# Decay rows of a gated DeltaNet fetched by transfers, and four changes of order around the attention of a two-layer fp32 model

## The chip, the cores and the metric

The kernel runs on one NeuronCore of a Trainium2 chip. The metric is the device time of one execution, in microseconds (us). The engines are TensorE (PE: matmuls and transposes, each with a weight load), VectorE (DVE), ScalarE (ACT), GpSimd (POOL) and SyncE (SP, which only issues transfers). POOL has a transfer queue of its own, beside SP's. A bank is one of eight PSUM tiles of 128 x 512 fp32.

## The reference, cut to what matters

512 tokens of width 1024 go through two layers. Each layer mixes tokens, then routes every token to 2 of 32 experts (in 4 groups), then adds a gated embedding. Layer 0 mixes with a gated DeltaNet of 8 heads, layer 1 with a dilated attention whose keys and values come from the state after layer 0.

```python
g = jnp.cumsum(g, axis=-1)                                  # per chunk and head, from g_log
decay = jnp.exp(jnp.where(causal, g[..., :, None] - g[..., None, :], -jnp.inf))
a = jnp.where(strict, beta[..., :, None] * kk * decay, 0.0) + jnp.eye(DN_CHUNK)
sol = lax.linalg.triangular_solve(a, rhs, left_side=True, lower=True, unit_diagonal=True)
attn = jnp.einsum('bhnid,bhnjd->bhnij', q, k) * decay
q_g = q * jnp.exp(g)[..., None]
...
q = (xn @ w_q).reshape(b, s, N_ATT_GROUPS, KV_PER_GROUP, Q_REP, HEAD_DIM)      # attention of layer 1
sc = jnp.where(valid, q k / sqrt(hd) + bias, -jnp.inf); p = softmax(sc)
...
el = xf @ w_re + b_re; top_p, top_i = lax.top_k(softmax(el of the best group), 2)   # routing
```

## The kernel before

Everything is fp32, weights are streamed by SP into a ring of ten slots of 2 MB, and the order on each engine is written out by hand; semaphores tie the engines together. A tile of 128 tokens is the unit (NT = 4); the kernel uses chunks of 128 in the DeltaNet. A matmul with fp32 operands stands in the trace as two records.

*DeltaNet, key half.* `keys(h)` runs once for each head. TensorE does half of the next head's projection (L741, or L778 for the values), two sums of squares (L70, L71), the four decay matmuls, the other half of the projection, and then the Gram matrices and transposes (L831, L833, L836). The decay matmuls (L823) multiply a broadcast of the head's log decays (`glogB`, written by VectorE in `decays`, L995) with the triangle `upto`: every partition of bank 5 then holds the running sum G along the row. VectorE subtracts the column G (`dif`, L1009), clips it both ways, scales query and key (L1017, L1019, before L831), and later makes L and A from the Gram matrices. ScalarE takes the logarithm and exponential for the norms, the exponentials of the clipped differences, and `eGrow` = exp of bank 5 (L1168).

*Inversion.* SP exports the blocks of L of each head to DRAM (`export`, L1242). When heads 0 to 3 are there, `gather` brings them back as 64 partitions, POOL inverts them (L685 to L692), SP scatters the result to DRAM (L1258) and fetches it for each head (`inverse`, L1267). Heads 4 to 7 follow the same way.

*DeltaNet, recurrence.* `recur(h)` starts with 32x32 matmuls (L857) that wait for the inverse of head h.

*Keys and values.* `Keys.tensor` transposes the last token tile (L1437); VectorE writes the even half of the chunks (L1507), ScalarE the odd half (L1480). Then come the projections of the six key heads (L1424) and between them the sums of squares, for which POOL makes the low part (L76).

*Attention.* TensorE projects query heads (L1586) between blocks of scores (L1608, L1612), transposes and products. `scores(0)` needs the three scaled query heads of VectorE (L1699).

*Second routing.* When VectorE has added the last attention output into H (L1738), TensorE transposes H (L373, 32 transposes), multiplies with the router, VectorE picks experts and writes the token index (L2119), POOL gathers the rows that SP has stored to DRAM (L2136), and TensorE turns them (L2150).

The lines that set the order ahead of the recurrence on SP:

```python
for h in range(HEADS - 1):
    if h == HEADS - 2:
        sp.wait_ge(s.zeroed, 1 + 16 * 2 * HEADS)
        scatter(0)
    export(h)
    if h + 3 < HEADS:
        weights(h + 3, 0)
    if h == GROUP - 1:
        gather(0)
w_out_first()
inverse(0)
inverse(1)
export(HEADS - 1)
gather(1)
```

Of the kernel before, what the change touches and what calls it, by code (L numbers as in the profile page):

```python
# [23 lines left out]
P = 128  # L24
# [351 lines left out]

def norm_tensor(pe, k, s, fresh=True, chunks=range(DC), banks=DC):
# [24 lines left out]
def gate_semaphores(k):  # L402
# [6 lines left out]
     g.acts, g.consts, g.parts, g.cleared, g.part_even, g.part_odd, g.folds) = (  # L409
        k.sem(f"dg_{name}") for name in  # L410
        ("early", "late", "cb", "ab", "eb", "shifted", "es", "ln", "eA", "glog", "sums", "eG", "diff", "steps",
         "acts", "consts", "parts", "cleared", "part_even", "part_odd", "folds"))
# [139 lines left out]
def gates_sums(pe, k, g):  # L552

    pe.wait_ge(g.glog, 1)
    glog = k.glog[:, :, :].rearrange("p t h -> p (t h)")
    pe.matmul(k.bank[3][:, 0:NT * HEADS], k.upto, glog, start=True, stop=True)
    pe.matmul(k.bank[3][:, NT * HEADS:2 * NT * HEADS], k.ones, glog, start=True, stop=True).then_inc(g.sums, 1)


def gates_scalar(act, k, g):  # L560
# [18 lines left out]
    act.wait_ge(g.sums, 1)  # L579
    act.activation(k.eG[:, :, :].rearrange("p t h -> p (t h)"), k.bank[3][:, 0:NT * HEADS],  # L580
# [74 lines left out]
def delta_semaphores(k):  # L655
    s = Net()
    (s.proj_qk, s.proj_vz, s.conv, s.conv_v, s.cstep, s.sil, s.sil_v, s.sil_z, s.sq, s.ssq, s.grow, s.gB,
     s.clip, s.ln, s.rn, s.qkn, s.grams, s.turned, s.dec, s.eg, s.kt, s.L, s.A, s.qg, s.vstep, s.zeroed,
     s.exported, s.blocks, s.init, s.inv, s.flipped, s.returned, s.tok, s.v_turned, s.X, s.Xs, s.Y, s.Vs,
     s.Z, s.Ts, s.kS, s.r, s.u, s.us, s.dS, s.St, s.o, s.osq, s.oss, s.ln_o, s.rn_o, s.og_step, s.og, s.low, s.olow, s.w_late) = (  # L660
         k.sem(f"dn_{name}") for name in
            ("proj_qk", "proj_vz", "conv", "conv_v", "cstep", "sil", "sil_v", "sil_z", "sq", "ssq", "grow",
             "gB", "clip", "ln", "rn", "qkn", "grams", "turned", "dec", "eg", "kt", "L", "A", "qg", "vstep",
             "zeroed", "exported", "blocks", "init", "inv", "flipped", "returned", "tok", "v_turned",
             "X", "Xs", "Y", "Vs", "Z", "Ts", "kS", "r", "u", "us", "dS", "St", "o", "osq", "oss", "ln_o",
             "rn_o", "og_step", "og", "low", "olow", "w_late"))
# [28 lines left out]
def delta(k, loads, following):  # L695
# [21 lines left out]

    low, high = slice(0, P // 2), slice(P // 2, P)
# [9 lines left out]
    with nc_block(k) as block:  # L728

        @block.tensor  # L730
        def _(pe):
# [78 lines left out]
            def keys(h, rest):  # L810
# [151 lines left out]
        def _(dve):  # L962
# [30 lines left out]
            def decays(h):  # L993

                dve.tensor_copy(k.glogB[:, :, :], bcast(head_of(k.glog, h), 2, P)).then_inc(s.gB, 1)  # L995

            def keys(h):
# [10 lines left out]
                dve.wait_ge(s.grow, h + 1)  # L1008
                dve.tensor_tensor(k.dif[:, :, :], four(bank[5][:, :]), bcast(head_of(k.G, h), 2, P),  # L1009
# [2294 lines left out]
```

## Time and profile before

| | before |
|---|---|
| median of 3 runs | 1705.66 us (1704.07 to 1707.74) |
| the profiled execution | 1707.62 us, span 1705.8 us |
| TensorE busy | 1667.0 us, 98% of the span |
| VectorE, ScalarE, POOL busy | 702.2, 450.0, 135.3 us |
| moved by transfers | 481.48 MB |
| granted TensorE clock | 0.999 of 2.4 GHz over the span |

The time of a run is that of the whole execution, the span runs from the first to the last instruction. Starts in the rows below count from the start of the span. The end of a matmul is modelled, so the distance between two starts says more than a duration.

### The profile page before, as it was taken

To read this page: it belongs to the slowest core of one execution; us is meant where nothing else is said; L and a number is where in the kernel's file an instruction comes from. 1 tells how busy PE (TensorE), PEld (TensorE's weight loads), DVE (VectorE), ACT (ScalarE), POOL (GpSimd) and SP (SyncE) were. 2 spreads that over 40 slices of the span, in tenths; PEclk is the share of its full clock that TensorE was granted. 3 is DMA by queue.
4 is the path that set the end of the run, shared out by engine and by line. 5 is a ranking of instruction groups with operands and counts; after the bars stand their busy time and mean duration, and the time that the engine had idled before them with its cause. 6 is when DMAs were issued, how large, how long until landed. Compare 5 with 4: busy or idle time off the path is not lost.

```text
span 1705.8 us, 20410 instructions
## 1 busy us (share of the span) xinstructions
PE 1667.0 (98%) x7512; PEld 794.5 (47%) x7512; DVE 702.2 (41%) x1562; ACT 450.0 (26%) x686; POOL 135.3 (8%) x190
## 2 busy tenths in 40 slices
PE   8999999999999999998999999999999999999998
PEld 5555555544343434343355564555344343433343
DVE  5778444414333434342333113366244343434241
ACT  5667233312101010010034716653110101101020
POOL 0036610000000000000000101100000000000000
PEclk9999999999999999999999999999999999999999
DMA  9121432397999999999981020049999999999951
GB/s 291 53 78 41 126 87 75 116 371 282 428 426 427 427 426 426 428 428 427 413 319 50 1 81 26 1 198 376 376 427 426 427 426 427 427 427 428 424 205 42
DMA packets 90939, 481.48 MB, mean 282 GB/s; under 512 B 22896, under 2 KB 40048, under 8 KB 64112
## 3 DMA queue, kind: packets, MB, share of 16 engines
q1 hardware_dynamic: 86256, 472.03, 68.4%
q0 software_dynamic: 4608, 8.40, 1.3%
q8 instruction: 53, 0.87, 0.2%
q14 instruction: 22, 0.18, 0.0%
HBM read 476.73 MB, written 12.06 MB: 287 GB/s over the span
## 4 chain that ended last, share of the span: by engine, by line
PE 62%; DMA 10%; SPq 2%; DVE 1%; ACT 1%; issue 0%; POOL 0%; POOLq 0%; DVEq 0%
PE bank L2271 20%; PE bank L2308 11%; DMA ring<-in_w 9%; PE bank L2779 6%; PE bank L2253 6%; PE bank L1586 5%; PE bank L1424 2%; SPq L2569 2%; PE bank L1461 2%; PE bank L2150 1%; PE bank L1596 1%; PE bank L1839 1%; PE bank L373 1%; PE bank L1464 1%; PE bank L2282 1%; DMA xg<-rows,index 1%
## 5 line engine op out<-in xcount | busy, mean ns | idle before, releaser
L2271 PE MATMUL bank<-ring,xT 128*64 128x512 f32 x2040 | 460.2, 597 | 16.4 <-DMA ring<-in_w 15.6
L2202 DVE TENSOR_TENSOR H<-H,bank 128x512 f32<-128x512 f32 x240 | 154.0, 683 | 291.8 <-PE bank L2253 291.8
L2271 PEld LDWEIGHTS bank<-ring,xT 128*64 128x64 f32 x2040 | 139.7, 136 | 279.9 <-issue 259.9
L2308 PE MATMUL bank<-ring,sg 128*64 128x512 f32 x1008 | 223.4, 595 | 1.1 <-DMA ring<-in_w 0.6
L2308 PEld LDWEIGHTS bank<-ring,sg 128*64 128x64 f32 x1008 | 70.4, 137 | 130.5 <-issue 124.5
L778 PE MATMUL bank<-ring,ring 128*128 128x512 f32 x256 | 129.9, 604 | 0.0
L2779 PE MATMUL bank<-ring,ring 128*128 128x512 f32 x256 | 110.5, 592 | 0.0
L2362 ACT ACTIVATE sg<-bank 128x512 f32<-128x512 f32 x32 | 19.1, 597 | 344.3 <-PE bank L2282 344.3
L2253 PE MATMUL bank<-high,Sb 128*128 128x512 f32 x240 | 106.8, 445 | 0.0
L2192 DVE SCALAR_TENSOR_TENSOR low<-bank,weight_now,high 128x512 fp32r<-128x512 f32 x60 | 45.1, 751 | 135.5 <-ACT high L2373 132.4
L741 PE MATMUL bank<-ring,ring 128*128 128x512 f32 x224 | 98.4, 592 | 0.0
L2373 ACT ACTIVATE high<-bank,weight_now 128x512 fp32r<-128x512 f32 x60 | 41.2, 687 | 212.4 <-PE bank L2308 212.2
L2253 PE MATMUL bank<-low,Sb 128*128 128x512 f32 x240 | 95.2, 397 | 0.0
L2136 POOL DMA_INDIRECT xg<-rows,index x32 | 31.9, 997 | 781.7 <-DVE index L2119 711.2
L1586 PE MATMUL bank<-ring,ring 128*128 128x512 f32 x192 | 85.8, 593 | 0.0
L2253 PEld LDWEIGHTS bank<-high,Sb 128*128 128x128 f32 x240 | 45.3, 189 | 78.9 <-issue 73.0
L2360 ACT ACTIVATE sg<-bank,slot_rstd 128x512 f32<-128x512 f32 x32 | 22.0, 688 | 223.8 <-PE bank L2271 223.8
L2779 PEld LDWEIGHTS bank<-ring,ring 128*128 128x128 f32 x256 | 48.3, 190 | 59.3 <-issue 59.3
L2165 DVE TENSOR_TENSOR sg<-sg,bank 128x512 f32<-128x512 f32 x32 | 22.0, 687 | 108.5 <-PE bank L2271 108.5
L741 PEld LDWEIGHTS bank<-ring,ring 128*128 128x128 f32 x224 | 41.6, 190 | 47.4 <-issue 47.4
L1586 PEld LDWEIGHTS bank<-ring,ring 128*128 128x128 f32 x192 | 35.3, 190 | 37.2 <-issue 36.8
L973 DVE SCALAR_TENSOR_TENSOR ring<-bank,conv_w,ring 128x511 f32<-128x511 f32 (+2 forms) x69 | 51.6, 748 | 2.2
(364 smaller groups left out, 1970.5 us busy)
## 6 DMA issues: line engine op xcount, KB each, us to landing
ring<-in_w SPq DMA_DIRECT2D x172, 2048.0 KB, 27.6
ring<-in_w SPq DMA_DIRECT2D x18, 1024.0 KB, 41.1
ring<-in_w_heads SPq DMA_DIRECT2D x15, 1024.0 KB, 7.3
ring<-in_w SPq DMA_DIRECT2D x26, 512.0 KB, 7.9
ring<-in_w_ple_gate SPq DMA_DIRECT2D x4, 2048.0 KB, 25.3
ring<-in_w SPq DMA_DIRECT2D x4, 1536.0 KB, 8.6
ring<-in_w_kv SPq DMA_DIRECT2D x3, 2048.0 KB, 19.9
ring<-in_b_w_q SPq DMA_DIRECT2D x3, 2048.0 KB, 19.3
```

Source lines behind the costliest of these rows:

```text
L741: m = pe.matmul(bank[j][:, :], w[:, c, j, :], k.xnT[:, c, :], start=(c == 0), stop=(c == DC - 1))
L778: m = pe.matmul(bank[j][:, :], w[:, c, j, :], k.xnT[:, c, :], start=(c == 0), stop=(c == DC - 1))
L973: ins = dve.scalar_tensor_tensor(out[:, n:], x[:, 0:SEQ - n], tap(CONV - 1 - n), out[:, n:], ALU.mult, ALU.add)
L1424: last = pe.matmul(bank[(j + 2) % 4][:, tokens], w[:, c, :], k.xnT[:, c, tokens], start=(c == 0), stop=(c == DC - 1))
L1586: last = pe.matmul(bank_of(n)[:, :], w[:, c, :], k.xhT[:, c, :], start=(c == 0), stop=(c == DC - 1))
L2192: dve.scalar_tensor_tensor(low, k.bank[2 + n][:, :], k.weight_now[:, 0:1], high, ALU.mult, ALU.subtract).then_inc(s.low, 1)
L2202: dve.tensor_tensor(out, out, k.bank[6 + j % 2][:, :], ALU.add).then_inc(s.added, 1)
L2253: last = pe.matmul(k.bank[6 + j % 2][:, :], k.Sb[:, t * P:(t + 1) * P], part, start=(m == 0), stop=(m == 1))
L2271: last = pe.matmul(out[e * SLOTS:(e + 1) * SLOTS, :], k.xT[:, at, e * SLOTS:(e + 1) * SLOTS], rows, start=(at == 0), stop=(at == DC - 1))
L2308: last = pe.matmul(k.bank[2 + n][e * SLOTS:(e + 1) * SLOTS, :], k.hT[:, c, e * SLOTS:(e + 1) * SLOTS], w[:, e, :], start=(c == 0), stop=(c ...
L2373: act.activation(parts_of(k, n)[0], k.bank[2 + n][:, :], ACT.Copy, scale=k.weight_now[:, 0:1]).then_inc(s.high, 1)
L2779: last = pe.matmul(k.bank[j % 2][:, :], k.xnT[:, c, t * P:(t + 1) * P], w[:, c, :], start=(c == 0), stop=(c == DC - 1))
```

## The change

The row of running sums is no longer made by TensorE for each head. One matmul behind the two for the sums (L569 after) makes all 32 rows (4 tiles x 8 heads) at once; ScalarE copies them, POOL stores them to DRAM (`G_rows`) and fetches the row of head 0 into every partition; SP fetches the rows of the other heads, each when `eGrow` of the head before it is done. `glogB`, its broadcasts and the decay matmuls are gone; `dif` and `eGrow` read `k.row` in SBUF, at the address where `glogB` was. The four changes of order: the two short key projections are split into even and odd halves; the third key projection is begun before the first sums; `scores(0)` moves behind the first chunk of the fifth query head; and the second routing transposes three chunks of three token tiles before it waits for the last tile.

```diff
@@ gates_sums, gates_scalar
+    pe.matmul(k.bank[3][:, NT * HEADS:2 * NT * HEADS], k.ones, glog, start=True, stop=True)
+    pe.matmul(k.bank[4][0:NT * HEADS, 0:P], glog, k.upto, start=True, stop=True).then_inc(g.sums, 1)
...
     act.wait_ge(g.sums, 1)
+    act.activation(k.row_parts, k.bank[4][0:NT * HEADS, 0:P], ACT.Copy).then_inc(g.rows, 1)
@@ delta: tensor, vector, scalar
-                pe.wait_ge(s.gB, h + 1)
-                wait(pe, s.eg, h)
-                wait(pe, s.clip, 2 * h)
-                for t in range(NT):
-                    last = pe.matmul(tile(bank[5], t), k.glogB[:, t, :], k.upto, start=True, stop=True)
-                last.then_inc(s.grow, 1)
...
-                dve.wait_ge(s.grow, h + 1)
-                dve.tensor_tensor(k.dif[:, :, :], four(bank[5][:, :]), bcast(head_of(k.G, h), 2, P),
+                dve.wait_ge(*((s.row, 16 * h) if h else (s.first_row, 16)))
+                dve.tensor_tensor(k.dif[:, :, :], k.row[:, :, :], bcast(head_of(k.G, h), 2, P),
...
-                if h + 1 < HEADS:
-                    decays(h + 1)
...
-                act.activation(k.eGrow[:, :], bank[5][:, :], ACT.Exp).then_inc(s.eg, 1)
+                act.activation(four(k.eGrow[:, :]), k.row[:, :, :], ACT.Exp).then_inc(s.eg, 1)
@@ delta: gpsimd, sync
             gates_pool(pool, k, g)
+            pool.wait_ge(g.rows, 1)
+            pool.dma_start(k.G_rows.rearrange("h t n -> t h n"), k.row_parts).then_inc(s.stored, 16)
+            pool.wait_ge(s.stored, 16)
+            pool.dma_start(k.row[:, :, :], row_of(0)).then_inc(s.first_row, 16)
...
+            def row(h):
+
+                sp.wait_ge(s.eg, h)
+                sp.dma_start(k.row[:, :, :], row_of(h)).then_inc(s.row, 16)
...
             for h in range(HEADS - 1):
+                row(h + 1)
@@ Keys.tensor
         pe.wait_ge(s.xnT, 1)
+        for j in range(KVPG):
+            project(j, slice(AHEAD * P, SEQ), range(4))
         pe.wait_ge(s.xnT_odd, 1)
         for j in range(KVPG):
-            project(j, slice(AHEAD * P, SEQ)).then_inc(s.proj, 1)
+            project(j, slice(AHEAD * P, SEQ), range(4, DC)).then_inc(s.proj, 1)
+        k.R.arrived(pe, 4)
+        project(KVPG, slice(0, SEQ), range(4))
         sums(0)
-        for j in range(KVPG, self.heads):
+        project(KVPG, slice(0, SEQ), range(4, DC)).then_inc(s.proj, 1)
+        sums(KVPG - 1)
+        for j in range(KVPG + 1, self.heads):
@@ attention
-            if head < LAST:
+            if b == -1:
+                project(head, range(1))
+                scores(0)
+                project(head, range(1, DC // 2))
+            elif head < LAST:
                 project(head, range(DC // 2))
...
-            if b + 2 < NB:
+            if 0 < b + 2 < NB:
                 scores(b + 2)
@@ route_tensor
+        pe.wait_ge(*settled[NT - 2])
+        turn_tiles(pe, k, range(SETTLED_CHUNKS), range(NT - 1))
         pe.wait_ge(*settled[NT - 1])
-    turn_residual(pe, k, s, DC)
+        for c in range(SETTLED_CHUNKS):
+            turn_tiles(pe, k, (c,), (NT - 1,)).then_inc(s.turned, 1)
+        for c in range(SETTLED_CHUNKS, DC):
+            turn_tiles(pe, k, (c,), range(NT)).then_inc(s.turned, 1)
```

At three places the order of instructions is shown. On TensorE, in the key half of the DeltaNet, one head before the change; L823 are the decay matmuls.

```order
L741 MATMUL bank<-ring_3,ring 128x512 x8
L70 MATMUL bank<-sq_high,ones_r 128x512
L71 MATMUL bank<-sq_low,ones_r 128x512
L70 MATMUL bank<-sq_high,ones_r 128x512
L71 MATMUL bank<-sq_low,ones_r 128x512
L823 MATMUL bank<-triangles,ring_4 128x128 x4
L741 MATMUL bank<-ring_3,ring 128x512 x8
L831 MATMUL bank<-ring_3 128x128 x4
```

The same head on TensorE after the change, where L756 is what L741 was, and L840 what L831 was.

```order
L756 MATMUL bank<-ring_3,ring 128x512 x8
L70 MATMUL bank<-sq_high,ones_r 128x512
L71 MATMUL bank<-sq_low,ones_r 128x512
L70 MATMUL bank<-sq_high,ones_r 128x512
L71 MATMUL bank<-sq_low,ones_r 128x512
L756 MATMUL bank<-ring_3,ring 128x512 x8
L840 MATMUL bank<-ring_3 128x128 x4
```

The decay row is gone from between the sums and the second half of the projection, in each of the eight heads. On ScalarE, at the gates ahead of the first head, before the change; L578 is the logarithm of the gates, L580 the exponential of the sums, L585 that of their rest, L1136 the first SiLU.

```order
L578 ACT_TABLE_LOAD
L578 ACTIVATE sp<-sp 128x32
L580 ACT_TABLE_LOAD
L580 ACTIVATE eG<-bank 128x32
L582 ACTIVATE eGlast<-bank 128x32
L585 ACTIVATE eGrest<-eGrest 128x32
L1136 ACT_TABLE_LOAD
```

The same place on ScalarE after the change (L590 is what L578 was, L593 what L580 was, L1138 what L1136 was).

```order
L590 ACT_TABLE_LOAD
L590 ACTIVATE sp<-sp 128x32
L592 ACTIVATE vz<-bank 32x128
L593 ACT_TABLE_LOAD
L593 ACTIVATE eG<-bank 128x32
L595 ACTIVATE eGlast<-bank 128x32
L598 ACTIVATE eGrest<-eGrest 128x32
L1138 ACT_TABLE_LOAD
```

The copy of the rows (L592) has come in ahead of the load of the exponential's table. On TensorE, at the start of the key projections, before the change; L1437 are the transposes of the last token tile.

```order
L1437 MATMUL bank<-consts,ring_4 128x128 x8
L1424 MATMUL bank<-ring_3,ring 128x128 x16
L70 MATMUL bank<-sq_high,ones_r 128x512
L71 MATMUL bank<-sq_low,ones_r 128x512
L1424 MATMUL bank<-ring_3,ring 128x512 x8
L70 MATMUL bank<-sq_high,ones_r 128x512
```

The same place on TensorE after the change (L1449 is what L1437 was, L1436 what L1424 was).

```order
L1449 MATMUL bank<-consts,ring_4 128x128 x8
L1436 MATMUL bank<-ring_3,ring 128x128 x16
L1436 MATMUL bank<-ring_3,ring 128x512 x4
L70 MATMUL bank<-sq_high,ones_r 128x512
L71 MATMUL bank<-sq_low,ones_r 128x512
L1436 MATMUL bank<-ring_3,ring 128x512 x4
L70 MATMUL bank<-sq_high,ones_r 128x512
```

Four of the eight chunks of the third projection now stand ahead of the first sums; the sixteen matmuls of 128 columns are the same number, in another order among themselves.

## Rows read from the trace of the kernel before

**Rows 1.** TensorE by time: start, length, engine, line, operation, operands, count.

```profile
...
56.67 1.05 PE L823 MATMUL bank<-triangles,ring 128*128 128x128 f32 x8
57.56 7.03 PE L741 MATMUL bank<-ring,ring 128*128 128x512 f32 x16
...
```

**Rows 2.** TensorE, key projections; in brackets idle time before, its releaser.

```profile
...
937.49 3.81 PE L1424 MATMUL bank<-ring,ring 128*128 128x128 f32 x32 [1.32 <-ACT ring L1480]
942.06 0.50 PE L70 MATMUL bank<-sq_high,ones_r 128*128 128x512 f32 x1 [0.75 <-POOL sq_low L76]
...
```

**Rows 3.** VectorE by time, key projections.

```profile
...
935.76 0.69 DVE L1507 TENSOR_TENSOR ring<-bank,g_kv 128x512 f32<-128x512 f32 x1 [7.39 <-PE bank L1437]
...
```

**Rows 4.** TensorE by time, 1008 to 1080 us.

```profile
...
1043.60 0.49 PE L1608 MATMUL bank<-ring,qT 128*128 128x128 f32 x2 [0.87 <-DVE qT L1699]
...
```

**Rows 5.** TensorE by time, 1155 to 1205 us.

```profile
...
1172.69 3.79 PE L373 MATMUL bank<-consts,H 128*128 128x128 f32 x32 [0.87 <-DVE H L1738]
...
1193.83 1.16 PE L2150 MATMUL bank<-consts,xg 128*128 128x128 f32 x8 [0.23 <-DMA xg<-rows,index]
...
```

**Rows 6.** Stretches: length; PE, PEld, DVE, ACT, POOL busy; clock; DMA share; GB/s.

```profile
...
40.00:41.00 1.00, 1.00 (x3) 0.38 (x2) 0.96 (x2) 1.00 (x1) 0.00 (x0) 1.00 0.09 33
408.00:409.00 1.00, 1.00 (x3) 0.38 (x2) 0.86 (x5) 0.60 (x1) 1.00 (x1) 1.00 0.00 0
1194.00:1195.00 1.00, 0.99 (x8) 0.80 (x8) 0.46 (x2) 1.00 (x3) 0.00 (x0) 1.00 0.00 0
...
```

**Rows 7.** ScalarE by time, 0 to 50 us.

```profile
...
28.14 1.28 ACT L580 ACT_TABLE_LOAD   x1
29.50 0.20 ACT L580 ACTIVATE eG<-bank 128x32 f32<-128x32 f32 x1
...
43.49 0.58 ACT L1168 ACTIVATE rnorm<-bank 128x512 f32<-128x512 f32 x1
...
```

**Rows 8.** VectorE by time, 20 to 65 us.

```profile
...
31.30 0.75 DVE L970 TENSOR_SCALAR ring<-bank,conv_w 128x512 f32<-128x512 f32 x1 [0.27 <-PE bank L763]
...
37.18 0.69 DVE L76 TENSOR_TENSOR sq_low<-ring,sq_high 128x512 fp32r<-128x512 f32 x1 [0.35 <-ACT ring L1140]
...
41.26 0.68 DVE L1009 TENSOR_TENSOR ring<-bank,G 128x512 f32<-128x512 f32 x1
...
43.59 0.69 DVE L1019 TENSOR_TENSOR ring<-ring,rnorm 128x512 f32<-128x512 f32 x1
...
```

**Rows 9.** TensorE by time, 0 to 65 us.

```profile
...
38.43 0.39 PE L70 MATMUL bank<-sq_high,ones_r 128*128 128x512 f32 x1
...
46.65 1.05 PE L831 MATMUL bank<-ring 128*128 128x128 f32 x8
...
```

**Rows 10.** DMA issues: queue, operation, count, size each, median us to landing.

```profile
...
inverses<-ring SPq DMA_DIRECT2D x16, 256.0 KB, 4.1
...
xg<-rows,index POOLq DMA_INDIRECT x32, 10.5
...
```

**Rows 11.** TensorE by time, 140 to 250 us.

```profile
...
177.58 0.44 PE L857 MATMUL bank<-ring,ring 32*32 32x32 f32 x16
...
```

**Rows 12.** SP's issues by time, 120 to 420 us.

```profile
...
167.22 5.47 SPq L1267 DMA_DIRECT2D ring<-inverses  x4
...
```

**Rows 13.** DMA issues, 167.6 to 169 us.

```profile
...
ring<-inverses SPq DMA_DIRECT2D x3, 256.0 KB, 9.1
```

**Rows 14.** VectorE by time, 1155 to 1205 us.

```profile
...
1188.50 0.15 DVE L2119 TENSOR_SCALAR index<-held 128x1 int32<-128x1 f32 x1
...
```

**Rows 15.** SP's issues by time, 1165 to 1215 us.

```profile
...
1172.57 0.32 SPq L222 DMA_DIRECT2D rows<-H  x1
...
```

**Rows 16.** DMA issues, 1172 to 1173 us.

```profile
...
rows<-H SPq DMA_DIRECT2D x1, 512.0 KB, 15.7
```

**Rows 17.** TensorE by time, 0 to 20 us.

```profile
...
7.47 5.38 PE L490 MATMUL bank<-consts,H 128*128 128x128 f32 x24 [0.67 <-DMA H<-in_x]
...
```

**Rows 18.** TensorE by time, 385 to 396 us.

```profile
...
390.89 3.79 PE L373 MATMUL bank<-consts,H 128*128 128x128 f32 x32 [1.79 <-PEq L3038]
...
```

More of the change, by code:

```diff
@@ L374, in turn_residual, with turn_tiles @@
         last.then_inc(s.turned, 1)
+SETTLED_CHUNKS = 3
+def turn_tiles(pe, k, chunks, tiles):
+    for c in chunks:
+        for t in tiles:
+            last = pe.transpose(k.bank[c][:, t * P:(t + 1) * P], k.H[:, t, c::DC], k.ident)
+    return last
 def norm_tensor(pe, k, s, fresh=True, chunks=range(DC), banks=DC):
@@ L408, in gate_semaphores @@
     (g.early, g.late, g.cb, g.ab, g.eb, g.shifted, g.es, g.ln, g.eA, g.glog, g.sums, g.eG, g.diff, g.steps,
-     g.acts, g.consts, g.parts, g.cleared, g.part_even, g.part_odd, g.folds) = (
+     g.acts, g.consts, g.parts, g.cleared, g.part_even, g.part_odd, g.folds, g.rows) = (
         k.sem(f"dg_{name}") for name in
         ("early", "late", "cb", "ab", "eb", "shifted", "es", "ln", "eA", "glog", "sums", "eG", "diff", "steps",
-         "acts", "consts", "parts", "cleared", "part_even", "part_odd", "folds"))
+         "acts", "consts", "parts", "cleared", "part_even", "part_odd", "folds", "rows"))
     return g
@@ L556, in gates_sums @@
     pe.matmul(k.bank[3][:, 0:NT * HEADS], k.upto, glog, start=True, stop=True)
-    pe.matmul(k.bank[3][:, NT * HEADS:2 * NT * HEADS], k.ones, glog, start=True, stop=True).then_inc(g.sums, 1)
+    pe.matmul(k.bank[3][:, NT * HEADS:2 * NT * HEADS], k.ones, glog, start=True, stop=True)
+    pe.matmul(k.bank[4][0:NT * HEADS, 0:P], glog, k.upto, start=True, stop=True).then_inc(g.sums, 1)
 def gates_scalar(act, k, g):
@@ L656, in delta_semaphores @@
     s = Net()
-    (s.proj_qk, s.proj_vz, s.conv, s.conv_v, s.cstep, s.sil, s.sil_v, s.sil_z, s.sq, s.ssq, s.grow, s.gB,
+    (s.proj_qk, s.proj_vz, s.conv, s.conv_v, s.cstep, s.sil, s.sil_v, s.sil_z, s.sq, s.ssq,
      s.clip, s.ln, s.rn, s.qkn, s.grams, s.turned, s.dec, s.eg, s.kt, s.L, s.A, s.qg, s.vstep, s.zeroed,
      s.exported, s.blocks, s.init, s.inv, s.flipped, s.returned, s.tok, s.v_turned, s.X, s.Xs, s.Y, s.Vs,
-     s.Z, s.Ts, s.kS, s.r, s.u, s.us, s.dS, s.St, s.o, s.osq, s.oss, s.ln_o, s.rn_o, s.og_step, s.og, s.low, s.olow, s.w_late) = (
+     s.Z, s.Ts, s.kS, s.r, s.u, s.us, s.dS, s.St, s.o, s.osq, s.oss, s.ln_o, s.rn_o, s.og_step, s.og, s.low, s.olow, s.w_late,
+     s.stored, s.row, s.first_row) = (
          k.sem(f"dn_{name}") for name in
-            ("proj_qk", "proj_vz", "conv", "conv_v", "cstep", "sil", "sil_v", "sil_z", "sq", "ssq", "grow",
-             "gB", "clip", "ln", "rn", "qkn", "grams", "turned", "dec", "eg", "kt", "L", "A", "qg", "vstep",
+            ("proj_qk", "proj_vz", "conv", "conv_v", "cstep", "sil", "sil_v", "sil_z", "sq", "ssq",
+             "clip", "ln", "rn", "qkn", "grams", "turned", "dec", "eg", "kt", "L", "A", "qg", "vstep",
              "zeroed", "exported", "blocks", "init", "inv", "flipped", "returned", "tok", "v_turned",
              "X", "Xs", "Y", "Vs", "Z", "Ts", "kS", "r", "u", "us", "dS", "St", "o", "osq", "oss", "ln_o",
-             "rn_o", "og_step", "og", "low", "olow", "w_late"))
+             "rn_o", "og_step", "og", "low", "olow", "w_late", "stored", "row", "first_row"))
     s.qk_landed = [k.sem(f"dn_qk_landed{i}") for i in range(2)]
@@ L716, in joined @@
         return a.rearrange("p (n b) -> p n b", b=1 << l)
+    row_of = lambda h: k.G_rows[h:h + 1, :, :].to_broadcast([P, NT, P])
     low, high = slice(0, P // 2), slice(P // 2, P)
@@ L1112, in _ @@
             gates_vector_sums(dve, k, g)
-            decays(0)
             conv_qk(0, 1)
@@ L1419, in sums, with project @@
             sum_of_squares(pe, k, bank[4 + j % 2], j % 2).then_inc(s.sums, 1)
-        def project(j, tokens):
+        def project(j, tokens, chunks=range(DC)):
             w = self.weights(j // KVPG)[:, :, j % KVPG * HD:(j % KVPG + 1) * HD]
-            for c in range(DC):
+            for c in chunks:
                 last = pe.matmul(bank[(j + 2) % 4][:, tokens], w[:, c, :], k.xnT[:, c, tokens], start=(c == 0), stop=(c == DC - 1))
@@ L3145, in build @@
             k.w_out = t["a_w_out"][0].rearrange("(h p) n -> p h n", p=P)
+            k.row_parts = k.vz[0:NT * HEADS, 1, 1, 0:P]
+            k.G_rows = nc.dram_tensor("G_rows", (HEADS, NT, P), F32, kind="Internal").ap()
             k.L_blocks = nc.dram_tensor("L_blocks", (2, 64, BLOCK * BLOCK), F32, kind="Internal").ap()
@@ L3168, in build @@
             k.cv = by_head[:, 6 * SEQ:9 * SEQ].rearrange("p (j n) -> p j n", j=3)
-            k.dif, k.glogB = (four(part(at, 1)) for at in (9, 10))
+            k.dif, k.row = (four(part(at, 1)) for at in (9, 10))
             k.eGrow = k.rnorm[:, 2, :]
```

4 lines of the change are left out of this document (2 added, 2 removed).

## The prediction

> **What bounds the kernel now.** The page, the waits by engine and then the timeline of each engine around the edited lines were read, in that order. TensorE is busy nearly all of the span, so time can only come from matmuls that vanish or from the few places where TensorE stands still. The edits touch four stages. In the key half of DeltaNet a head is one unbroken run on TensorE, and the four decay matmuls (eight records) stand in it with 57.56 - 56.67 = 0.89 us [rows 1]. The key-value stage has two waits, 1.32 us for ScalarE's odd chunks and 0.75 us for POOL's sq_low; in the first, the even chunks are ready at 935.76 + 0.69 = 936.45, about 1 us before the odd ones [rows 2, 3]. The first scores wait 0.87 us for the third scaled query [rows 4]. The second routing waits 0.87 us for the last addition into H [rows 5].
>
> What is saved early must survive both expert stages, which stream weights at the rate of the DMA. Both streams have a pause that TensorE's progress ends: the DMA engines are idle at 408 us and at 1194 us [rows 6]. A shift of TensorE before it therefore moves the stream with it, so I let early savings pass in full.
>
> **The decay rows, part by part.** Removed: 8 x 0.89 = 7.12 us of TensorE [rows 1], and on VectorE eight broadcasts, which lie beside it. Reading the row from SBUF instead of a bank changes VectorE's difference and ScalarE's exponential by little, and both lie beside TensorE.
>
> Added, at the start: one matmul with 128 columns. A quarter of a decay group gives 0.89 / 4 = 0.22 us; zero is the other bound if it overlaps; I take 0.22. Added on ScalarE: a copy and, as the order shows, the load of the exponential's table now stands behind that copy. Before, the load (1.28 us from 28.14) ran while ScalarE waited for the sums, and eG started at 29.50 [rows 7]. Now it comes after them: 0.22 + 0.2 for the copy (eG took as much) + 1.28 puts eG 1.7 us later. VectorE's convolution at 31.30 waited for TensorE by then and loses its broadcast ahead of it (0.4 us), so it slips some 1.0 us, and so does the second sq_low at 37.18, to an end near 38.9 [rows 8]. TensorE took its second sum at 38.43 [rows 9], so it slips 0.5 us there, the matmul included. Bounds for this cost: 0.2 and 1.0; I take 0.5.
>
> The first row: ScalarE's copy ends near 29.9; then POOL stores 16 KB, waits, and fetches 256 KB. VectorE wants it at 41.26 [rows 8], now about 42.0. From there to the end of the key's product (43.59 + 0.69) it took 3.0 us, without the broadcast 2.7, so that product would end at 44.7; L831, which needs it, goes from 46.65 to 46.65 - 0.89 + 0.5 = 46.3. A landing up to 43.4 is thus free [rows 8, 9]. No transfer of this form is in the trace. The nearest are the zero fills of 256 KB, in these very microseconds, with 4.1 us to landing, and POOL's own gathers (512 KB) with 10.5 us [rows 10]. Two times 4.1 and 1 us each for POOL to pick up (a guess) gives 40.1; two times 10.5 gives 52.9. I take the low end, since the fills are of the same size and time and the queues are nearly empty at 40 us (share 0.09) [rows 6]: no cost, with 9.5 us as the far end. The DMA: Bandwidth & Descriptors page of the Trainium skill (Anatomy of one DMA) gives 2.0 us plus bytes over 436 GB/s for a transfer from POOL's queue; by it (an estimate) the row would land near 36.5 and the sum be the same.
>
> Rows 1 to 7: SP issues row h+1 when eGrow of head h is done (44.07 for the first, 43.49 + 0.58) [rows 7]; VectorE wants it one head, about 18 us, after 41.26 (the second sum of head 0 is at 38.43, that of head 1 just ahead of 56.67) [rows 1, 8, 9]. That is some 15 us of cover for a transfer of about 4 [rows 10]. On SP what is queued behind is the export of L of the same head, which is computed later than eGrow, so it is not held. Without the cover each head would pay what exceeds 15 us.
>
> **Where the 7.1 us go.** The recurrence starts with L857, which needs the inverse of head 0. TensorE reached it at 177.58 without a wait [rows 11]. The two transfers of that inverse were issued from 167.22, the second near 167.84 with 9.1 us to landing, so at 176.9 [rows 12, 13]: a margin of 0.6 us. These transfers hang on POOL's inversion of heads 0 to 3, which starts when L of head 3 is exported. Only four heads' decay matmuls lie ahead of that. So the landing moves by 4 x 0.89 - 0.5 = 3.1 us, to 173.9, while TensorE arrives 7.12 - 0.5 = 6.6 us earlier, at 171.0. A new wait of 2.9 us stands at L857, and this part gives 177.58 - 173.9 = **3.7 us**, not 6.6. From there the recurrence and the second inversion (it hangs on SP's export behind the same transfers) move together. Bounds: 3.0 (start cost 1.0) and 6.6 (no wait).
>
> **The four changes of order.** Key-value stage: the first halves of the two short projections (16 of the 32 records in 3.81 us, 1.9 us) fill the odd chunks' wait except 0.3 us until 936.45; half of the third projection (8 records of 0.44 us, by the 7.03 us of sixteen) covers sq_low with 3.5 us [rows 1 to 3]. Of 1.32 + 0.75 = 2.07 us, 1.8 go; one more change between matmul kinds costs about 0.2. **1.6 us**; bounds 1.1 and 1.8. Scores: one chunk, 2 records of 0.44 = 0.88 us, goes into the wait of 0.87, and the scores themselves start no later. **0.8 us**; bounds 0 and 0.87. What follows there (the next sums, ScalarE's roots) is tied to the projections and moves along.
>
> Routing: nine transposes of 3.79 / 32 = 0.12 us go into the wait of 0.87 [rows 5], so the logits come 0.8 us earlier. What is late next is the gather of token rows. VectorE's index was ready at 1188.50 + 0.15 = 1188.65 [rows 14]; the last of the stored rows, issued at 1172.57, took 15.7 us, to 1188.27 [rows 15, 16]. The store does not move, so the gather can start 0.4 us earlier at most. TensorE's fill work ended 0.23 us before the gather had landed [rows 5], so it now only waits longer. **0.2 us**; bounds 0 and 0.87.
>
> Sum: 3.7 + 1.6 + 0.8 + 0.2 = 6.3 us. The profiled execution took 1707.62 us, so 1701.3; it stood 2.0 above the median of the runs shown (1705.66), so on the median **1699.4 us**, with 1697.8 to 1701.1 as this case's own range.
>
> **The rivals.** *A: all of the decay matmuls pass.* If the inverse comes earlier than I reckon (POOL loses VectorE's broadcasts as company on SBUF, and less may stand in the queue), L857 doesn't wait: 6.6 in place of 3.7, 1696.5 us. For it: 9.1 us is long for 256 KB against the fills' 4.1 [rows 10, 13]. Against: the 2 MB of w_out are issued ahead of it in both kernels. Chance 0.13.
>
> *B: the new wait costs the clock.* At the kernel's start, after TensorE had stood still from the beginning, the transposes took 5.38 / 24 = 0.22 us each; those of the first routing, after 1.79 us idle, 3.79 / 32 = 0.12 us [rows 17, 18]. The new wait of 2.9 us is longer than any wait after the start. If it drops TensorE from 2.4 to 1.2 GHz, the price by the opening is at most 32 x 0.1 = 3.3 us: 1702.7. The TensorE: Matmul & The Clock Gate page of the Trainium skill (Part 1) has idling send the array back to half rate until it has worked again; the trace bears out both levels, but no idle time of this length. Chance 0.11.
>
> *C: the savings ahead of the expert streams are swallowed by them*, 1703.1 us if the 3.7 go. Against: the pauses in [rows 6]. Chance 0.05.
>
> *D, slower: the first row comes late.* Its place is the wait of VectorE's first difference. Each microsecond after 43.4 delays head 0, L of head 3, POOL and the recurrence alike; past 43.4 + 6.3 = 49.7 the kernel is slower than before, and at 52.9 it ends at 1708.9. For it: POOL's queue has only the 10.5 us gathers to show [rows 10]. Against: those ran beside 2 MB transfers queued for the whole stage, here the queues drain at 40. The SBUF — State Buffer page of the Trainium skill (Who interferes with whom) adds that VectorE's two-port copies keep POOL from writing descriptors; by it the row would slip further only while such copies run, and the one broadcast in that stretch is removed. Chance 0.11: half of it slower, the rest within 0.2% or still faster.
>
> **How the numbers follow.** The main case has 0.60. Within 0.2% (3.4 us) is about what a measurement of this kernel can't tell from no change. Faster: 0.60 + 0.13 + 0.03 of D = 0.76. Same: B, C and 0.03 of D, 0.19. Slower: 0.05. The range 1696.0 to 1703.0 holds the main case, A and B, 0.84.
>
> **What would show it.** Right: no decay matmuls between the sums and the second half of a projection; VectorE's first difference without a DMA wait; an idle time of 2 to 4 us before the first 32x32 matmuls of the recurrence, released by a DMA; no wait before the last chunks of the key-value projection above 0.4 us; no wait at the first scores; in the second routing a longer wait for the gathered rows. Wrong: no wait at the recurrence (A), slow matmuls behind it (B), a DMA wait of VectorE near 42 us (D), or an idle pause at 408 or 1194 us that has grown by what was saved (C).

## The result and the profile after

The changed kernel is slower, where faster was forecast.

| | before | after |
|---|---|---|
| median | 1705.16 us of 6 runs (1704.07 to 1707.74) | 1711.47 us of 6 runs (1708.68 to 1713.90) |
| ratio to before | | 1.0030, 95% interval 1.0020 to 1.0041 |
| the profiled execution | 1707.62 us, span 1705.8 | 1708.68 us, span 1706.9 |
| mean granted TensorE clock | 0.999 | 0.997 (0.995 to 0.997 over its runs) |

The profiled execution after is the quickest of its six, so a median one has lost some 3 us more than its trace shows. First the page after: 62 records of TensorE matmuls and as many weight loads fewer than the 7512 of before, and 4.2 us less work. The last row is new: the down product of the experts, `down_product` (line 2308 before, 2337 now), has idle time ahead of it that nothing in the profile releases. Before, it had 1.1 us in all.

```profile
PE 1662.8 (97%) x7450; PEld 787.0 (46%) x7450; DVE 702.0 (41%) x1554; ACT 450.7 (26%) x687; POOL 137.6 (8%) x192
...
L2337 PE MATMUL bank<-ring,sg 128*64 128x512 f32 x1008 | 226.4, 600 | 7.9 <-issue 7.2
```

The waits of TensorE after, costliest first: line, what ended the wait; total us, times, longest.

```profile
PE bank L2300 <- DMA ring<-in_w: 14.1, 22, 1.2
PE bank L2337 <- issue: 7.2, 2, 5.6
...
PE bank L866 <- DMA ring<-inverses: 2.5, 1, 2.5
...
PE bank L2179 <- DMA xg<-rows,index: 1.6, 2, 1.3
```

The waits that the change was aimed at are gone from this list: those for ScalarE's odd chunks and POOL's sq_low [rows 2], for the scaled query [rows 4], for H [rows 5]; of the first, 0.3 us for VectorE's even chunks is left, as forecast. The wait for the gathered rows has grown. Two new ones have come: 2.5 us for the inverse at the recurrence, as forecast, and 7.2 us of "issue" (idle time that nothing in the profile explains), which no step of the prediction had.

TensorE by time after, at the two places that answer to [rows 11] and [rows 5] (start, length, line, operands, count; in brackets the idle time ahead and its releaser):

```profile
167.41 3.17 PE L793 MATMUL bank<-ring,ring 128*128 128x512 f32 x7
173.03 0.44 PE L866 MATMUL bank<-ring,ring 32*32 32x32 f32 x16 [2.45 <-DMA ring<-inverses]
...
1169.69 3.75 PE L384 MATMUL bank<-consts,H 128*128 128x128 f32 x32
1173.37 3.67 PE L1924 MATMUL bank<-ring,w_router 128*36 128x512 f32 x16
...
1191.94 1.16 PE L2179 MATMUL bank<-consts,xg 128*128 128x128 f32 x8 [1.34 <-DMA xg<-rows,index]
```

And VectorE's first difference after, which answers to the row of 41.26 in [rows 8]:

```profile
42.22 0.69 DVE L1014 TENSOR_TENSOR ring<-ring,G 128x512 f32<-128x512 f32 x1 [0.98 <-DMA ring<-G_rows]
...
44.23 0.68 DVE L1022 TENSOR_TENSOR ring<-ring,rnorm 128x512 f32<-128x512 f32 x1
```

with the matmuls of TensorE that take the product of its last row (46.65 in [rows 9]):

```profile
45.71 1.05 PE L840 MATMUL bank<-ring 128*128 128x128 f32 x8
```

Now the place of the loss. TensorE at the end of the first expert stage, before:

```profile
847.55 0.40 PE L2253 MATMUL bank<-low,Sb 128*128 128x512 f32 x1
848.20 7.09 PE L2308 MATMUL bank<-ring,sg 128*64 128x512 f32 x32 [0.26 <-DMA ring<-in_w]
855.31 0.47 PE L2239 MATMUL bank<-high,Sb 128*128 128x512 f32 x1
```

and after, at both stages' ends:

```profile
840.96 0.40 PE L2282 MATMUL bank<-low,Sb 128*128 128x512 f32 x1
846.93 9.14 PE L2337 MATMUL bank<-ring,sg 128*64 128x512 f32 x32 [5.58 <-issue]
856.09 0.47 PE L2268 MATMUL bank<-high,Sb 128*128 128x512 f32 x1
...
1625.65 3.62 PE L2337 MATMUL bank<-ring,sg 128*64 128x512 f32 x14 [0.25 <-DMA ring<-in_w]
1630.92 4.51 PE L2337 MATMUL bank<-ring,sg 128*64 128x512 f32 x18 [1.64 <-issue]
```

TensorE gets to the last pair's down product 6.6 us earlier than before, stands still for 5.58 us, and then needs 9.16 us from its first down matmul to the next kind of matmul, where before it needed 7.11. The clock says why. Stretches after: length, busy time of PE, PEld, DVE, ACT, POOL, granted clock, DMA share, GB/s:

```profile
840.00:845.00 5.00, 1.35 (x6) 0.60 (x4) 2.69 (x8) 0.60 (x1) 0.00 (x0) 0.93 1.03 400
845.00:850.00 5.00, 3.07 (x8) 1.12 (x10) 0.00 (x0) 0.00 (x0) 0.00 (x0) 0.50 1.02 371
850.00:855.00 5.00, 5.00 (x22) 1.65 (x20) 0.00 (x0) 0.52 (x1) 0.00 (x0) 0.89 1.03 378
```

After the pause the granted clock is 0.50, which is 1.2 of 2.4 GHz. At the second stage's end it stays at 1.00:

```profile
1625.00:1630.00 5.00, 4.02 (x16) 1.19 (x14) 2.03 (x7) 0.00 (x0) 0.00 (x0) 1.00 1.03 399
1630.00:1635.00 5.00, 4.08 (x18) 1.33 (x18) 0.45 (x1) 0.69 (x1) 0.00 (x0) 1.00 1.02 372
```

So the first stage loses 5.58 + 2.05 = 7.6 us, the second 1.64 us and 1.05 more before the next kind of matmul, 10.3 us together; the 1.05 us isn't the clock's, and what it is stays open. Stage by stage (starts in us, from TensorE's rows by time):

| first matmul of | before | after | difference |
|---|---|---|---|
| gate projections | 20.95 | 20.10 | -0.85 |
| recurrence | 177.58 | 173.03 | -4.55 |
| expert stage 1 | 413.90 | 409.32 | -4.58 |
| last down product, stage 1 (end of the row ahead) | 847.95 | 841.36 | -6.6 |
| next work behind it | 855.31 | 856.09 | +0.78 |
| key-value projections | 923.94 | 924.73 | +0.79 |
| values | 986.24 | 985.04 | -1.20 |
| last output projection | 1157.92 | 1155.95 | -1.97 |
| second router | 1176.41 | 1173.37 | -3.04 |
| expert stage 2 | 1195.33 | 1193.44 | -1.89 |
| transposes behind stage 2 | 1641.99 | 1643.00 | +1.01 |

What does TensorE wait for at 841? Two rows show the transfers of one microsecond, in which a packet of the queue for instructions landed (queue; packets, MB, busy share), first after and then before:

```profile
q1 hardware_dynamic: 160, 0.38, 99.0%
q8 instruction: 1, 0.02, 6.6%
```

```profile
q1 hardware_dynamic: 44, 0.39, 91.5%
q8 instruction: 1, 0.02, 6.7%
```

Each such packet is 0.02 MB. After, this one lands at 844 to 845 us, inside the pause, while the weight stream fills the queues (99%). Before, it landed at 835 to 836, 12 us ahead of the down product. From 674 us (before: 662) until then no such packet is in either trace, while TensorE turns in its loop over the pairs. That this queue brings TensorE's program shows in the pages, before and then after:

```profile
q8 instruction: 53, 0.87, 0.2%
```

```profile
q8 instruction: 52, 0.85, 0.2%
```

TensorE's built program has 13635 words of 64 bytes before, or 0.87 MB, and 13503 after. So theory 1: *the change took 131 instruction words out of TensorE's program ahead of the first expert loop and 132 ahead of the second (31 matmuls of four words and some waits), and that moved the place of every later word in the blocks in which the program is fetched.* The rivals: theory 2, TensorE is merely early and waits for data; theory 3 (rival B of the prediction), the new wait at the recurrence costs the clock.

The Trainium skill, Runtime: NRT & Kernel Launch (Instruction fetch mechanics), has an engine's program refilled in blocks of 16 KiB, 256 instructions, prefetched in sequence, and says that a taken branch whose target isn't there forces a fetch before execution can go on. The packets of 0.02 MB agree, and in the built programs a branch does stand there: behind the last pair (179 words) it jumps over the 302 words of the extra passes, which no trace here runs, to the down product.

### The profile page after: what moved, and what is told of

It reads as the page before. It is cut to its first block, busy times and chain, and to the rows that moved or that the text cites. A ratio compares the mean times of both kernels' runs of the same rounds, so it can differ in the third digit from the quotient of the medians.

```text
span 1706.9 us, 20280 instructions
## 1 busy us (share of the span) xinstructions
PE 1662.8 (97%) x7450; PEld 787.0 (46%) x7450; DVE 702.0 (41%) x1554; ACT 450.7 (26%) x687; POOL 137.6 (8%) x192
## 4 chain that ended last, share of the span: by engine, by line
PE 62%; DMA 11%; SPq 2%; DVE 1%; issue 1%; ACT 1%; POOLq 0%; DVEq 0%
PE bank L2300 20%; PE bank L2337 11%; DMA ring<-in_w 10%; PE bank L2808 6%; PE bank L2282 6%; PE bank L1604 5%; PE bank L1436 2%; SPq L2598 2%; PE bank L1479 2%; PE bank L2179 1%; PE bank L1614 1%; DMA rows<-H 1%; PE bank L1482 1%; PE bank L2311 1%; PE bank L1861 1%
## 5 line engine op out<-in xcount | busy, mean ns | idle before, releaser
L2300 PE MATMUL bank<-ring,xT 128*64 128x512 f32 x2040 | 459.9, 597 | 14.8 <-DMA ring<-in_w 14.1
L2300 PEld LDWEIGHTS bank<-ring,xT 128*64 128x64 f32 x2040 | 139.8, 136 | 278.1 <-issue 259.0
L756 PE MATMUL bank<-ring,ring 128*128 128x512 f32 x224 | 98.4, 592 | 0.0
L756 PEld LDWEIGHTS bank<-ring,ring 128*128 128x128 f32 x224 | 42.0, 190 | 48.0 <-issue 47.4
```

What stands on the lines that cost most here:

```text
L756: m = pe.matmul(bank[j][:, :], w[:, c, j, :], k.xnT[:, c, :], start=(c == 0), stop=(c == DC - 1))
L2300: last = pe.matmul(out[e * SLOTS:(e + 1) * SLOTS, :], k.xT[:, at, e * SLOTS:(e + 1) * SLOTS], rows, start=(at == 0), stop=(at == DC - 1))
```

## The experiments

**The place of the loops, set by hand.** The expert loop on TensorE is 1463 words long; the last pair, the jump and the down product follow. A directive can place the loop's head in a block. At slot 0, a block ends 73 words into the last pair; at slot 129 the whole pair and the jump lie in one block, and the target 485 words behind the loop lies in the block after next; at slot 68 a block ends 5 words behind the loop, so the target's block is the next one, and the block after that begins 32 words into the down product. These word counts are those of the built programs; no run shows at which slots the loops of the two kernels stand without the directive.

```diff
-    with pe.Fori(1, turns) as j:
+    with pe.bass.Fori(1, turns, engines=[pe.engine], head_slot={pe.engine: 0}) as j:
```

> The changed kernel, with one directive ahead of each of the two expert loops on TensorE: the first instruction of the loop is placed at slot 0 of a block of 256 instruction words, in place of wherever the code ahead of it lets it fall. Nothing else differs. Theory 1 (code position): the idle 5.58 and 1.64 us before and in the last pair's down product are TensorE waiting for a block of its instructions. With the loop's head at slot 0 the last pair crosses a block boundary 73 words after the loop, and the block that the branch to the down product enters has then been fetched about 15 us ahead. Both idle times go, and so does the halved clock behind the first: about 1708.7 - 7.4 - 2.7 = 1698.6 us, 1697 to 1702. Theory 2 (early arrival): TensorE is 6.6 us ahead there, and what it waits for is the stream of weights, which didn't move: the idle time stays, 1709 to 1713. Theory 3 (clock): something lowers the clock from the recurrence on: 1707 or more.

Measured: 1700.74 us (1698.51 to 1703.10), ratio to before 0.9972, interval 0.9961 to 0.9984. The same matmuls in the same order are 10.7 us quicker than without the directive. The pause and the slow matmuls are gone; the down product of stage 1:

```profile
842.62 7.09 PE L2337 MATMUL bank<-ring,sg 128*64 128x512 f32 x32 [0.35 <-DMA ring<-in_w]
```

TensorE's packet of instructions now lands at 829.5 us, 13 us ahead. Theory 2 falls: TensorE is 5.6 us ahead of before at this row and waits for nothing but 0.35 us of weights. Theory 3 can't be the loss either, since the new wait at the recurrence is still there, with 2.50 us.

The converse, on the kernel before:

> The kernel before, with the same directive, but the loop's head at slot 129 of a block. By theory 1 the whole last pair up to its branch then lies in one block and the branch goes to the block after next: both stages wait for it, some 5 to 6 us each, with the slow matmuls behind it 7 to 8: 1705.2 + 14 to 16 = 1719 to 1721 us; at least 1712. By theories 2 and 3 no more than a few tenths of a microsecond: 1705 to 1706.

Measured: 1722.26 us, ratio 1.0095 (1.0080 to 1.0111), against 1705.32 of before. The kernel before gets two pauses by its code's place alone:

```profile
PE bank L2308 <- issue: 11.2, 2, 5.6
```

Behind them it needs 8.90 and 9.36 us for the down product in place of 7.09. 11.2 + 1.8 + 2.3 = 15.3 of the 16.9 us.

> The kernel before with the loops' heads at slot 0: a control of what the directive itself costs or gives. Theory 1: before had no wait for instructions in the last pair, so nothing changes: 1705.3 within 1 us. If 1701 or so came out, part of what the first experiment gained would be the directive's own, and not the change's.

Measured: 1705.93 us against 1705.75, ratio 0.9999 (0.9990 to 1.0008): no effect of the directive itself is seen.

> The changed kernel with the loops' heads at slot 68: a block then ends 5 words behind the loop, so the block of the branch's target is fetched during the whole last pair, and the one behind it only from the branch on; it begins some 32 words into the down product. Theory 1 in its finer form: no wait ahead of the down product, but one of 1 to 3 us inside it after 12 to 18 of its 32 matmul records, in each stage, as the second stage of the changed kernel had it (1.64 and 1.0 behind): 1700.7 + 2 x 2.7 = 1706 us, 1703 to 1708. If only the distance of the branch mattered: 1701.

Measured: 1702.79 us, ratio 0.9987 (0.9978 to 0.9996). The waits stand where the arithmetic of the blocks put them, inside the down product, but are shorter than expected, and in this trace the clock held:

```profile
842.55 4.48 PE L2337 MATMUL bank<-ring,sg 128*64 128x512 f32 x19 [0.32 <-DMA ring<-in_w]
847.71 3.22 PE L2337 MATMUL bank<-ring,sg 128*64 128x512 f32 x13 [0.68 <-issue]
...
1620.69 4.48 PE L2337 MATMUL bank<-ring,sg 128*64 128x512 f32 x18 [0.35 <-DMA ring<-in_w]
1625.70 3.65 PE L2337 MATMUL bank<-ring,sg 128*64 128x512 f32 x14 [0.53 <-issue]
```

From the end of the last pair to the first matmul out of the awaited block it took 847.71 - (842.55 - 0.32) = 5.48 us and 1625.70 - (1620.69 - 0.35) = 5.36 us. At the second stage of the changed kernel it was 1630.92 - (1625.65 - 0.25) = 5.52, and where nothing covered the jump 5.55 to 5.61. The time is nearly the same each time, and the matmuls that can run meanwhile only hide a part of it. That fits a block that is asked for when TensorE enters the one ahead of it.

**The words put back, without a directive.**

```diff
 def turn_input(pe, k, g):
 
+    for _ in range(262):
+        pe.wait_ge(g.x[0][0], 0)
     for t in range(NT):
```

> The changed kernel, with 131 instruction words put at the start of TensorE's program (waits for a count of zero, which are over at once, while TensorE stands for the constants until 4.7 us): everything behind them lies in the blocks where it lay in the kernel before (TensorE's program has 132 words less in the change). Theory 1: no idle time at the last pair's down product, as in the kernel before: 1698.6, 1697 to 1702 us, or up to 2 us more if the 131 words take longer than the 4.7 us. Theories 2 and 3: 1709 to 1713.

Measured: 1710.98 us, which by the time alone speaks against theory 1. The trace tells otherwise. The first transposes began at 15.08 us, not 4.7; if the 131 words (two waits each) filled all of that, they took 0.115 us apiece:

```profile
15.08 5.25 PE L503 MATMUL bank<-consts,H 128*128 128x128 f32 x32 [15.08 <-issue]
```

Its gate projections start at 28.42 us against 20.10, 8.3 late, and its down product has no pause in either stage (7.09 us for its 32 records, 0.34 and 0.32 us idle, for weights). The wait at its recurrence was 3.02 us and cost the clock (0.71 in the stretch behind it), so that its first routing starts at 396.73 us against the 386.56 of the changed kernel with the loops at slot 0, 10.2 late. 1710.98 - 10.2 = 1700.8, beside the 1700.74 of that kernel: the mechanism was as expected, my price for a word was wrong.

**The branch.** TensorE's code of the extra passes is left out (no other engine's):

```diff
-        more_experts(pe, k, m, r, layer, lambda n, i, pair: more_tensor(pe, k, s, m, n, i, pair),
...
-                     extra=extra)
         expert_down_last(pe, k, s, last, layer)
```

> The changed kernel without the code of the extra passes on TensorE alone (they serve tokens beyond an expert's places; no row of them is in any trace here). So no branch stands between the last pair and its down product, and the 302 words that it jumps over are gone; no directive. Theory 1, that it is the jump to a block not yet fetched: TensorE's program runs straight on, the next block is asked for one block ahead, and neither wait comes: 1700.7, as with the loops at slot 0 (1699 to 1702.5). If a block boundary near the end of a long loop costs by itself, jump or no jump: 1704 to 1712.

Measured: 1701.20 us, ratio 0.9972 (0.9962 to 0.9982), and no "issue" at the down product in either stage (0.4 us once, near the start). Without the jump the place in the blocks costs nothing here, so it is the jump to a block not yet fetched that stalls, at some 5.6 us a time beside a full weight stream. The rule of the Trainium skill on taken branches (Runtime: NRT & Kernel Launch, Instruction fetch mechanics) agrees with these runs. Whether the fetch would be quicker with idle queues, no run shows.

**Parts of the change.**

> The kernel before with the four changes of order alone (decay rows as before). TensorE's program is one word shorter ahead of the second expert loop and equal ahead of the first. Prediction's terms: 1.6 (key-value) + 0.8 (scores) + 0.2 (routing) = 2.6: 1705.2 - 2.6 = 1702.6 us. By the trace of the changed kernel 1.99 + 0.77 and nothing from the routing = 2.8: 1702.4. Theory 1 sees no stall in it; theory 2 lets the second stage stand by what is earlier, so 1705; theory 3 (the recurrence lowers the clock) has no part here: 1702.5.

Measured: 1702.62 us, ratio 0.9986 (0.9977 to 0.9995), 2.7 us less than before (0.9 to 3.9 by the interval). The order's sum came out as forecast; its single terms are below.

> The decay rows alone, with no directive. TensorE's program is 130 words shorter ahead of both expert stages, as in the whole change. Theory 1: the wait of some 5.6 us with slow matmuls behind it comes back in the first expert stage, and the one inside the down product in the second: 10 us over the same kernel with loops at slot 0, so 1712 (1710 to 1714). Theory 2: 1705. Without theory 1 the change's loss would have to come from the order.

Measured: 1714.51 us, ratio 1.0054 (1.0040 to 1.0067). The loss is the decay rows': they take out all but one of the words ahead of the loops (131 in this run's built program).

```profile
846.62 9.37 PE L2309 MATMUL bank<-ring,sg 128*64 128x512 f32 x32 [5.56 <-issue]
```

> The decay rows alone (attention and second routing in the order of before), with both expert loops' heads at slot 0. By the prediction's term 3.7 us less than before, 1701.6; by the traces of the kernels so far (recurrence 3.7 us earlier against the first gate projection, of which 3.1 are left at the first expert matmul) 1705.3 - 3.1 = 1702.2; by the difference of the whole change with loops at 0 and the order alone (1700.74 against 1702.62) only 1.9: 1703.4. Theory 3 (the new wait at the recurrence costs the clock): 1705 or more.

Measured: 1704.73 us, ratio 0.9993 (0.9984 to 1.0002). That is only 1.0 us by the medians (0.3 slower to 2.7 faster by the interval), where 3.7 was forecast, although its recurrence starts at 173.29. Eight of the eleven runs have a mean clock of 0.997 or 0.998 (mean 1705.5 us); of before, none of 27 is under 0.999. The stretches around the new wait, in this run's trace:

```profile
170.00:175.00 5.00, 2.42 (x20) 1.16 (x19) 0.78 (x3) 0.00 (x0) 0.00 (x0) 0.82 0.98 244
175.00:180.00 5.00, 5.00 (x39) 2.65 (x37) 2.08 (x5) 0.00 (x0) 0.82 (x4) 0.84 0.57 177
```

TensorE stood for 2.58 us here and worked on at a lower clock; in the changed kernel's own trace it stood for 2.45 us and kept 1.00. From the first join to the routing it took 215.1 us here and 213.6 there.

**The wait at the recurrence.** Idle matmuls in it, on the rows alone and on the whole change, both with the loops at slot 0:

```diff
                     pe.wait_ge(s.A, HEADS)
+                    keep_busy(pe, k, bank[6], 4)
                 pe.wait_ge(s.inverse[h % 2], 32 * (h // 2 + 1))
```

> The decay rows alone with the loops at slot 0, and the four idle matmuls in the wait ahead of the first join. Theory B, that the clock lost at this wait is what is missing of the rows' 3.7 us: clock 0.999 or 1.0 in every run, and 3.1 us under before, as the three runs of the rows alone that kept the clock (1702.7): 1702.5, 1701.5 to 1703.5. If something else is missing: 1704.7 as without the idle matmuls.

Measured: 1702.48 us, ratio 0.9984 (0.9974 to 0.9994). Ten of twelve runs have a clock of 0.999 or 1.0; the other two took 1707.6 and 1708.0. With TensorE busy the rows give 3.4 us by the medians, 1.0 to 4.4 by the interval. That overlaps with the one without the idle matmuls, so the times make a gain from them likely and don't show it.

> The changed kernel with the loops at slot 0, and four idle matmuls (256 columns, into a bank that is free; some 2.2 us by the 1.03 us of two) in the new wait of 2.5 us ahead of the first join of the recurrence. They compute nothing that is used. Theory B (the wait costs the clock in many executions): of the eleven runs of the rows alone, eight had a mean clock of 0.997 or 0.998 and took 1705.5 on the mean, three had 0.999 or 1.0 and took 1702.7. With TensorE kept busy every run has 0.999 or 1.0, and the median falls from 1700.74 by 1 to 2.5: 1698.2 to 1699.7. If the clock isn't lost at this wait: 1700.7, with 0.998 in most runs as before.

Measured: 1700.55 us, ratio 0.9968 (0.9956 to 0.9980). All six runs have 0.999 or 1.0, and the wait is down to 0.35 us with the clock at 1.00:

```profile
170.00:175.00 5.00, 4.64 (x45) 2.88 (x44) 1.02 (x4) 0.00 (x0) 0.00 (x0) 1.00 1.01 249
```

But the median is only 0.2 us under that without the idle matmuls, whose seven runs had lost the clock in four; that lies inside what the runs can tell. So for the whole change the clock is shown; its price doesn't show in the medians.

> The other way round: two in place of four of these matmuls ahead of the first join, so that the wait there grows from 2.5 to 4.2 us and the two stand behind the last head: 1.76 us more. Theory B: the clock falls in every run (mean 0.998 or less), with up to 3.3 us: 1700.74 + 1.76 + 1 = 1703.5, up to 1705. Without it: 1702.5, with a clock of 1.0 in as many runs as before.

```diff
                 if h == 0:
-                    take(rest, 4)
+                    take(rest, 2)
```

Measured: 1703.53 us, ratio 0.9987 (0.9978 to 0.9996), from which 1702.5 can't be told. The wait is 3.94 us, nine of eleven runs have 0.997 or 0.998, and in its trace

```profile
170.00:175.00 5.00, 2.99 (x21) 1.82 (x22) 0.57 (x2) 0.00 (x0) 0.00 (x0) 0.54 0.75 171
```

From the first join to the routing it takes 217.4 us; less the 1.72 us of moved matmuls that is 2.1 us more than with the clock kept.

> The changed kernel with the loops at slot 0, and six in place of four of the later projections' matmuls taken ahead of the first join: two of 0.88 us that would come behind the last head stand in the new wait, so about 0.75 us of it are left. Nothing is computed twice. If the new wait of 2.5 us is all there is: 1.76 us less, 1699.0. With theory B the clock holds as well, 1 to 2.5 us more: 1696.5 to 1698. If the later fill that is now missing opens other waits: 1700.7.

The edit is the same line with 6. Measured: 1717.05 us, ratio 1.0071 (1.0057 to 1.0084), worse than all that was expected. The wait fell to 0.7 us, but the matmuls taken ahead shift every later fill by two, and a projection now asks for its bank before VectorE's convolution has read it, once a head:

```profile
PE bank L793 <- DVE ring L982: 12.3, 6, 2.0
```

## Why the prediction was wrong

*The edits touch four stages* is the sentence that failed. The sum was made of matmuls and waits; that TensorE's program gets shorter, and what lies where in it, was no term. It costs 10.3 us in the trace and 1711.47 - 1700.74 = 10.7 by the medians, more than the whole gain, in two places that no edit touches. (The spans of the two traces, 1706.9 and 1698.7, differ by 8.2 only; in the one with the pauses TensorE waited 14.1 us for weights at L2300, in the other 16.0.) Nothing in the trace of before warned by a wait, since the kernel before happened to lie well; its packet at 835 us, 12 us ahead of the code that needed it, was there to be read.

*The pauses in the streams, so savings pass in full* [rows 6]. The weight stream did move: its first issue behind the pause stands at 410.44 us against 415.02, and TensorE reaches the end of stage 1 6.6 us early. Rival C is refuted. What was passed on was then lost at the jump.

*Decay rows, 3.7 us.* The recurrence starts 4.55 us earlier in a trace that began 0.85 us earlier: 3.7, with a new wait of 2.45 us where 2.9 was forecast [rows 11 to 13]. From the gate projections to the recurrence the eleven traces with the rows took 152.4 to 154.3 us, the four without them 156.5 to 157.5. One part was mis-sized: at 45.71 the first Gram matrices are 0.94 us earlier, of which 0.85 is the trace's, so the start cost 0.8 and not 0.5. And not all of it is passed on, as the prediction had it: from the first join to the routing the four traces without the rows took 213.0 to 213.4 us, the six with them that kept the clock 213.5 to 214.1. As a time, 3.4 us came out with idle matmuls and 1.0 without.

*Rival B, the clock at the new wait*, had 0.11 and at most 3.3 us. It happens in most runs of the rows alone, so it is far likelier than I made it. From the first join to the routing three traces that lost the clock there took 215.0 to 215.1 us, 1.4 to 1.5 more than the 213.6 of the changed kernel, and it is 2.1 behind the longer wait: under half to two thirds of the 3.3. The granted clock of 0.82 and 0.84 is a mean over 5 us of the two levels, 1.2 and 2.4 GHz. The Trainium skill, TensorE: Matmul & The Clock Gate (Part 1), has idling send the array back to half rate; the rows agree.

*The first row, no cost* [rows 8, 10]. VectorE's first difference does wait, 0.98 us, which I had listed as a sign against me. The fetch from POOL's queue took 7.9 us to landing, not 4.1, and landed at 42.2. VectorE's product ended at 44.23 + 0.68 = 44.91, 0.8 us before TensorE took it at 45.71. The result stands; the margin was 0.8 us and not 3.3, so it was luck in part. By the DMA: Bandwidth & Descriptors page of the Trainium skill (Anatomy of one DMA), 2.0 us plus bytes over 436 GB/s, it would have landed an estimated 5.3 us earlier; the measurement decides.

*Key-value stage, 1.6 us* came out at 62.30 - 60.31 = 1.99 us from its first projection to the values, above my upper bound of 1.8; the 0.2 taken off for one more change between matmul kinds, for which no row was named, didn't show. *Scores, 0.8* at 0.77. *Routing, 0.2*: the router comes 1.07 us earlier, and 1.15 us are given back, 1.11 of them in the wait for the gathered rows (1.34 where 0.23 stood [rows 5]): nothing. The three together, forecast at 2.6, make 2.7 by the traces and 2.7 by the run of the order alone.

With the stalls out of the way the change is worth 4.6 us (interval 2.7 to 6.6) where the sum said 6.3; the forecast 1699.4 stands against 1700.74, and 1700.55 with idle matmuls, the lowest median found, which can't be told from 1700.74 but beats both kernels. What part of the missing 1.7 us is the clock, at the recurrence and once also at the gather, isn't settled: with the clock held in all six runs the gain was 4.6 us as well (3.4 to 7.5); in the trace without the branch the clock fell at the gather too:

```profile
1185.00:1190.00 5.00, 3.74 (x16) 1.90 (x18) 2.08 (x5) 2.40 (x4) 0.00 (x0) 0.78 0.03 8
```

## What to carry to other kernels

An edit that adds or removes instructions ahead of a loop moves all later code in the fetched blocks: look in the trace for the packets of instructions, and for each jump ask whether its target's block was fetched before TensorE gets there. Where a loop is followed by a jump, place the loop, or leave out the jump, and compare kernels only with that place held; here it was worth more than the whole change. A wait of a few microseconds that an edit opens on TensorE is worth a trial with cheap idle matmuls. Read their effect from the clock and the time of all runs and not from one trace: here the clock held in sixteen of eighteen runs, and neither gain in time, 2.2 and 0.2 us, is clear of the noise.

## What was not expected of the hardware

- A jump on TensorE to a block of instructions not yet there cost 5.55 to 5.61 us of idle time in four places of three kernels, beside a weight stream of 371 to 400 GB/s in the trace after, and the down product behind it took 1.8 to 2.3 us longer.
- The block behind the target's, where it began 18 or 19 matmul records on, made TensorE wait 0.53 and 0.68 us; 13 or 14 records on, 1.96 and 1.64. From the end of the last pair it is 5.4 to 5.5 us in all four.
- 131 words that only wait for a count of zero held TensorE's first matmul until 15.08 us, at most 0.115 us a word.
- At the recurrence TensorE lost its clock behind waits of 2.54, 2.58, 3.02 and 3.94 us and kept it behind 2.25, 2.45, 2.47 and 2.50 us, in one trace each; at the gather it lost it behind 1.33 us in one trace and kept it behind 1.34 in another.
- Four idle matmuls in such a wait left 0.35 and 0.23 us of it, and kept the clock there in both traces.
